# The product of gathered compression pages and block weights on GpSimd instead of VectorE

### Which function is being tuned?

```python
def nsa_compress(kv_all, wk, wv):
    n_b, s_len = kv_all.shape[:2]
    nc = s_len // CMP_BLK
    blk = kv_all[:, :nc * CMP_BLK].reshape(n_b, nc, CMP_BLK, 2, B_KV_HEADS, HEAD_DIM)
    kc = jnp.einsum('bnjhd,jd->bnhd', blk[:, :, :, 0], wk)
    vc = jnp.einsum('bnjhd,jd->bnhd', blk[:, :, :, 1], wv)
    return kc, vc
...
    kvc_all = jnp.concatenate([from_pages(past['bc']), kvc_new], 1)
...
    kcmp, vcmp = nsa_compress(kvc_all, lp['cmp_wk'], lp['cmp_wv'])
```

### What was edited?

The 16 multiplies of each layer move from VectorE's program to GpSimd's, behind the mean subtraction of the norm ahead of the mixer. Operands, buffers and semaphores are the same. GpSimd waits itself for the small weights (`small_in`).

```diff
@@ gpsimd
                 subtract_mean(3 * l)
+
+                pool.wait_ge(small_in, 16 * 17 * DEPTH)
+                for m in range(2 * DEC):
+                    k = l * 2 * DEC + m
+                    pool.wait_ge(bc_in[k % 2], 64 * (k // 2 + 1))
+                    pages = bc_pages[:, k % 2, :, :]
+                    nc.gpsimd.tensor_tensor(pages, pages, cmp_w[:, l, :].unsqueeze(1).to_broadcast([P, 4, 256]), ALU.mult)\
+                        .then_inc(bc_weighted, 1)
 
                 pool.wait_ge(state_ready, l + 1)
@@ vector, mix(l)
-                weighted = [0]
-
-                def weight():
-
-                    k = l * 2 * DEC + weighted[0]
-                    weighted[0] += 1
-                    dve.wait_ge(bc_in[k % 2], 64 * (k // 2 + 1))
-                    pages = bc_pages[:, k % 2, :, :]
-                    tt(pages, pages, cmp_w[:, l, :].unsqueeze(1).to_broadcast([P, 4, 256]), ALU.mult).then_inc(bc_weighted, 1)
-
-                weight()
-                weight()
                 split_low(l, WIN_USE + 1)
...
-                weight()
                 v_read()
...
-                        weight()
                         ps = bank_v()
...
                     if g == 2:
-                        weight()
                         ps = bank_v()
```

### What did one profiled run look like?

The page is one execution under the profiler, slowest core; times in us unless marked ns, Lnnn a source line. Parts: engine busy times, 40 slices in busy tenths (PEclk is TensorE's granted clock), DMA queues, the critical chain, the costliest instruction groups (busy, mean ns, idle before and its releaser), DMA issues.

```text
span 1417.5 us, 24670 instructions
## 1 busy us (share of the span) xinstructions
PE 1267.9 (89%) x9662; PEld 1120.3 (79%) x9662; DVE 856.7 (60%) x1675; ACT 533.8 (38%) x792; POOL 105.8 (7%) x160
## 2 busy tenths in 40 slices
PE   6999997997778889999989999799878779999993
PEld 5999996554555689999989999765546558999993
DVE  5555558774564686555685545678456556755453
ACT  3333345321334363343453333533123434533331
POOL 9000001001000020000030000100200002000001
PEclk9999998999779999999999999999968799999997
DMA  7554574756063343546635546676532614454540
GB/s 260 193 181 159 151 244 156 238 187 202 31 174 79 106 169 130 178 144 193 227 123 178 178 133 196 210 238 204 165 117 80 160 60 139 159 178 160 164 124 31
DMA packets 254824, 226.70 MB, mean 160 GB/s; under 512 B 12628, under 2 KB 234946, under 8 KB 254594
## 3 DMA queue, kind: packets, MB, share of 16 engines
q1 hardware_dynamic: 250530, 220.79, 48.7%
q0 software_dynamic: 4192, 4.53, 1.0%
HBM read 221.42 MB, written 3.86 MB: 159 GB/s over the span
## 4 chain that ended last, share of the span: by engine, by line
PE 70%; DVE 15%; ACT 5%; SPq 4%; issue 2%; DMA 2%; POOL 0%; DVEq 0%; ACTq 0%
PE bank L771 18%; PE bank L773 18%; PE bank L772 18%; PE bank L661 8%; DVE w_low L1531 3%; PE bank L940 3%; ACT x L1254 2%; PE bank L1002 1%; SPq L427 1%; PE bank L1052 1%; SPq L459 1%; DVE bc_pages L2004 1%; SPq L436 1%; DVE rstd L1615 1%; DVE bc_pages L2021 1%
## 5 line engine op out<-in xcount | busy, mean ns | idle before, releaser
L771 PE MATMUL bank<-x_high,w_low 128*128 128x264 f32 x1312 | 376.0, 287 | 18.0 <-DVE w_low L1531 6.6
L1531 DVE TENSOR_TENSOR w_low<-weights,w_high 128x2048 fp32r<-128x2048 f32 (+1 forms) x172 | 350.0, 2054 | 63.6 <-ACT w_high L1221 57.6
L773 PE MATMUL bank<-x_high,w_high 128*128 128x264 f32 x1312 | 378.2, 288 | 0.0
L772 PE MATMUL bank<-raw_high,w_high 128*128 128x264 f32 x1312 | 375.9, 287 | 0.0
L771 PEld LDWEIGHTS bank<-x_high,w_low 128*128 128x128 f32 x1312 | 251.4, 192 | 19.9 <-issue 9.5
L772 PEld LDWEIGHTS bank<-raw_high,w_high 128*128 128x128 f32 x1312 | 248.9, 190 | 0.0
L773 PEld LDWEIGHTS bank<-x_high,w_high 128*128 128x128 f32 x1312 | 248.9, 190 | 0.0
L771 PE MATMUL bank<-hidden_high,w_low 128*128 128x264 f32 x704 | 200.1, 284 | 0.0
L773 PE MATMUL bank<-hidden_high,w_high 128*128 128x264 f32 x704 | 200.1, 284 | 0.0
L772 PE MATMUL bank<-hidden_low,w_high 128*128 128x264 f32 x704 | 199.5, 283 | 0.0
L1221 ACT ACTIVATE w_high<-weights 128x1408 fp32r<-128x1408 f32 (+1 forms) x96 | 148.5, 1588 | 29.4 <-DMA weights<-in_w_in_dram 29.4
(11 more groups left out here) (338 smaller groups left out, 1777.3 us busy)
## 6 DMA issues: line engine op xcount, KB each, us to landing
weights<-in_ffn_wg_dram SPq DMA_DIRECT2D x44, 1024.0 KB, 5.0
weights<-in_ffn_wu_dram SPq DMA_DIRECT2D x44, 1024.0 KB, 7.3
weights<-in_ffn_wd_dram SPq DMA_DIRECT2D x64, 704.0 KB, 5.6
weights<-in_w_in_dram SPq DMA_DIRECT2D x20, 1024.0 KB, 5.7
bc_pages<-in_cache_bc_kv_dram SPq DMA_DIRECT2D x128, 128.0 KB, 2.3
ring<-in_cache_bs_kv_dram SPq DMA_DIRECT2D x96, 128.0 KB, 2.1
ring<-in_cache_bw_kv_dram SPq DMA_DIRECT2D x12, 512.0 KB, 3.9
weights<-in_cache_bs_kv_dram SPq DMA_DIRECT2D x32, 128.0 KB, 2.4
```

The lines of the kernel that those rows point to most:

```text
L771: mm(out, w_low, v_high, start=start, stop=False)
L772: mm(out, w_high, v_low, start=False, stop=False)
L773: return mm(out, w_high, v_high, start=False, stop=stop)
L1531: tt(low(k, half), raw(k, half), high(k, half).bitcast(F32), ALU.subtract).then_inc(low_done, 1)
```

### How fast was the old version?

| what | value |
|---|---|
| time, median of 3 runs | 1424.03 us (1420.29 to 1424.23) |
| span of the profiled execution (its own time is not given beside it) | 1417.5 us |
| TensorE, VectorE, ScalarE, GpSimd busy | 1267.9, 856.7, 533.8, 105.8 us |
| `bc_pages` multiplied on VectorE (L1751) | 32 times 1221 ns, 38.9 us |
| first and last start of L1751 | 232.1 and 1014.7 us |
| page load from issue to landing, median | 2.3 us |

### Did it help?

Slower: a run takes 0.72% more time than it did.

| what | before | after |
|---|---|---|
| median of the runs taken together | 1423.85 us (1420.29 to 1424.23, 5 runs) | 1432.04 us (1429.29 to 1436.99, 5 runs) |
| ratio, 95% interval | | 1.0072 [1.0050, 1.0094] |
| span of the profiled execution | 1417.5 us | 1430.3 us (its own time 1432.04 us) |
| VectorE busy, GpSimd busy | 856.7, 105.8 us | 859.6, 185.0 us |

The kernel is 8.2 us slower at the medians; the ratio, 0.72%, is 10.3 us. The two spans differ by 12.8 us: by its span the profiled execution of before took about 1419 us, less than the median (an estimate, from the 1.7 us between time and span after).

A forecast was written before the change was run, and what follows sets the result against it. TensorE's input projection was taken as the bound, hiding all but about 9 us of VectorE's weighting. Terms of -2.5, +2, +1 and +2 us gave +2.5 us per layer, +5 us in two: 1429 us, range 1418 to 1440.

The forecast's parts named there:

- The norm: GpSimd's first two pages start while VectorE makes the normalised input's low halves, for which TensorE waits: +2 us per layer.
- The gates: Two waits per layer came from pages queued behind the recurrent gates on VectorE; GpSimd does these early: about -2.5 us.
- The late page: The page landing at 309 us, which TensorE waits for at once: its weighting on GpSimd grows by about 2 us.
- The third page: Third page TensorE waits for in each layer's input projection, also late: adds about 1 us per layer.
- the two late pages: The page landing at 309 us and the third page, weighted more slowly on GpSimd: +2 and +1 us per layer.
- The other side: Engines hardly disturb each other and SyncE's loads start earlier: both layers gain about 3 us, 1418 us; faster had chance 0.18.

### Why was the prediction right in its direction, and which term was too small?

The prediction was 1429 us, 1418 to 1440, slower by 5 us, because GpSimd's first two pages would disturb the norm (+2 us per layer), late pages would be weighted more slowly (+2 and +1 us), and pages queued behind the recurrent gates would come earlier (-2.5 us). Measured were 1432.04 us, 8.2 us more than before at the medians and 10.3 us by the ratio of 1.0072 [1.0050, 1.0094].

The main cause of the loss is the first two pages of each layer. With these four multiplies alone on GpSimd the kernel lost 7.2 us (ratio 1.0050 [1.0032, 1.0069]); with the other 28 alone on GpSimd it lost 1.4 us (1.0010 [0.9993, 1.0027]); and with all 32 on GpSimd but held back until the norm had ended it lost 2.2 us (1.0029 [1.0002, 1.0056]). In the change they start right behind GpSimd's mean subtraction, while VectorE scales the input and makes its low halves, for which TensorE waits. Both sides read two operands from SBUF, and then only one of the two engines goes on: two VectorE operations of 0.42 us show 2.58 and 2.57 us beside pages of 2.5 us, and the last low half ends 17.3 us behind the copy of the norm's mean instead of 13.3 us.

A page is here one load of four, number 0 to 15 in a layer. The moments at which TensorE begins to read one, in us behind the copy of the norm's mean, show the terms one by one (first layer / second layer, from the timelines of TensorE):

| page | before | after | only pages 0, 1 on GpSimd | all but 0, 1 on GpSimd |
|---|---|---|---|---|
| 0 | 16.8 / 16.9 | 20.9 / 20.9 | 20.8 / 22.5 | 16.8 / 16.8 |
| 2 | 24.2 / 24.2 | 28.3 / 29.6 | 28.2 / 29.9 | 24.7 / 25.1 |
| 5 | 43.1 / 43.1 | 47.2 / 48.5 | 47.1 / 49.0 | 44.1 / 44.0 |
| 6 | 53.4 / 53.4 | 55.7 / 57.1 | 57.4 / 59.2 | 52.6 / 52.5 |
| 9 | 72.8 / 72.8 | 74.6 / 76.0 | 76.8 / 78.7 | 71.6 / 71.4 |
| 11 | 87.1 / 87.1 | 88.9 / 90.3 | 91.1 / 93.0 | 85.9 / 85.7 |
| 12 | 91.7 / 91.0 | 94.8 / 95.4 | 95.7 / 97.0 | 91.8 / 90.8 |
| 13 | 98.0 / 98.9 | 103.9 / 103.3 | 102.0 / 103.3 | 100.5 / 97.2 |

- **The norm, forecast as +2 us per layer, was +4.0 and +4.1 us** (page 0: 20.9 against 16.8 and 16.9). This is the term that was mis-sized. The forecast's row for how much one engine holds the other up was a VectorE subtraction of 0.97 us, against a later one of 0.45 us, beside a GpSimd operation of 0.8 us; the +2 us itself was put without a sum. But the wait follows the size of the operation in the way: beside a page of 2.5 us the VectorE operation shows 2.58 us, beside a quarter of a page 0.95 us. VectorE came to its first undisturbed operation behind the two pages 4.3 us later than before (12.3 against 8.0 us behind the copy), and to the end of the last low half 4.0 us later.
- **The gates, forecast as -2.5 us, gave 2.3 us back**: the lag (after less before) falls from 4.1 us at page 5 to 1.8 us at page 9 in the first layer, from 5.4 to 3.1 us in the second. VectorE's multiply no longer stands between the recurrent branch and the page. It fell by 2.3 us in both layers of all five kernels with these pages on GpSimd, and by nothing where they stayed on VectorE.
- **The late page, forecast as +2 us, was +1.2 us** (the lag grows from 1.8 us at page 11 to 3.1 us at page 12, and from 3.1 to 4.3 us). The multiply took 2.35 us and not the estimated 3.2 us: scaling the 264-column subtraction by elements was too much.
- **The third page, forecast as +1 us**, cost 0.1 us in the first layer of the trace and 1.3 us in the second (from page 1, with lags of 4.0 and 4.1 us, to page 2, with 4.1 and 5.4 us).
- **Not forecast was TensorE's clock behind the late page.** In the first layer of after, the product behind page 12 took 9.2 us instead of 6.3 us (from page 12 to page 13), after a wait of 3.9 us and at a granted clock of 0.68, in part at the lower level of 1.2 GHz. It is not steady: 6.3 and 7.9 us in the two layers of before, 9.2 and 7.9 us in those of after. With page 12 on GpSimd it was between 6.3 and 9.2 us in ten layers of five kernels, 8.3 us in the mean, against 6.7 us in four layers of the two kernels with it on VectorE. The clock varies at the norm as well: with the first two pages alone on GpSimd, page 0 lags by 4.0 us in the first layer and by 5.6 us in the second, where the granted clock in the 6.5 us ahead of it was 0.62. How much of the medians is due to it no run shows by itself.

At page 13 the lag is 5.9 and 4.4 us, 10.3 us in the two layers; the 8.2 us of the medians come from other executions. The shift also reached what follows, as forecast: from the first layer's copy to the second's it is 694.5 us after, against 687.6 us.

So the direction and the mechanism were as forecast. The rest of the sum came out near zero as forecast (-2.5 + 2 + 1 = +0.5 us per layer; with the other 28 multiplies alone on GpSimd 1.4 us in two layers were measured), though partly by luck: the two late pages together were put 1.7 and 0.5 us too high in the two layers, and the clock, 2.8 us in the first, was left out. The term of the norm was put at half of what it is. The other side, 1418 us if the engines hardly disturb each other, needed VectorE operations of the usual 0.42 us beside GpSimd's pages; they took 2.58 us.

GpSimd's lower speed as such is not most of the loss, since the same work held back behind the norm lost 2.2 us. There its pages hold up small VectorE operations, and one page waited itself for two weight splits of VectorE (6.68 us for the page), so that TensorE read it 2.0 us late in one layer. With the first two pages put ahead of the subtraction the kernel lost 4.8 us: they held up VectorE's weight splits (6.04 us for two instead of 3.16 us), but TensorE waited only 0.8 and 1.4 us there; the rest of that loss is not explained by a run.

### What carries over to other kernels?

Before work is moved to GpSimd, read what VectorE does at that moment and who waits for it: here an operation with two SBUF operands stood still for a whole GpSimd operation (2.58 us instead of 0.42 us), so the price was near GpSimd's duration on VectorE's path, not the difference of the two engines' speeds. If the path is VectorE's, hold GpSimd's work back by a semaphore until it has passed; cutting the two pages into quarters only made the engines take turns (1431.90 us, against 1432.04 us uncut). Freeing VectorE of 38.9 us was worth 2.3 us per layer here, since nearly all of it was hidden behind TensorE.

### What did the runs show of the hardware that was not expected?

- At the norm the engines took turns: eight quarters of a page and eight VectorE operations, which follow each other in 0.34 us when undisturbed, alternate at 0.88 us a pair. The turns are not strict: with all pages held back behind the norm, a GpSimd page waited for two VectorE splits in a row (4.48 us) and shows 6.68 us; in the second layer a page came in between the two splits, which then show 7.68 us.
- Also operations with one small operand in SBUF wait: a VectorE `tensor_scalar` on 24x2 elements took 2.41 us and a copy of 24 columns 1.98 us beside a GpSimd page, 0.15 and 0.16 us before. The same section of the Trainium skill's page "SBUF — State Buffer" lists copies and `tensor_scalar`, under conditions on their operands, among the operations that can take the shared ports; the two rows agree.
- A duration in the profile contains such waits: VectorE lost 38.9 us of multiplies and shows 859.6 us of busy time, against 856.7 us before.
- GpSimd's time for a large operation did not follow from that of a small one: the shortest multiply of 1024 columns took 2.34 us (2.28 ns per column), the shortest subtraction of 264 took 0.73 us (2.77 ns per column).
